# Eight wide products of constants ahead of the scale section's sums, and VectorE scales the activations of odd k

### What is the reference?

```python
mod = jnp.dot(jax.nn.silu(c), w_ada) + b_ada
shift1, scale1, gate1, shift2, scale2, gate2 = jnp.split(mod[:, None, :], 6, axis=-1)

h = rms_norm(x, norm1_w) * (1.0 + scale1) + shift1
proj = jnp.dot(h, w_in)
...
merged = gate_dn * jnp.dot(y_dn, w_dn_proj) + gate_sw * jnp.dot(y_sw, w_swa_proj)
x = x + gate1 * jnp.dot(merged, w_out)

h = rms_norm(x, norm2_w) * (1.0 + scale2) + shift2
u = jnp.square(jax.nn.relu(jnp.dot(h, w_mlp_in)))
x = x + gate2 * jnp.dot(u, w_mlp_out)
```

### Which lines change?

TensorE gets eight products of 512 columns, `ones` by the first four blocks of `le`, between the sums of section 0 and those of section 1. The first four wait for partial sum 29, the other four for partial sum 30 (of 32). Their result goes to a bank that is not in use and nobody reads it. For odd k ScalarE writes `act_hi` straight from `xs` in one activation, and VectorE computes `scaled` itself with one `tensor_scalar` before it subtracts. Even k stay as they were.

```diff
+WARM = 8
...
+    odd_scaled = sem("odd_scaled")
...
         for k in range(KT):
             if k >= 4:
                 act.wait_ge(lo_made, k - 3)
-            act.activation(scaled[k % 4][:, :], xs[:, k, :], ACT.Identity, bias=mod[:, SH1 + k:SH1 + k + 1], scale=gain[:, 0, k:k + 1]).then_inc(scaled_done, 1)
-            act.wait_ge(scaled_done, k + 1)
-            act.activation(act_hi[:, k, :], scaled[k % 4][:, :], ACT.Copy).then_inc(hi_made, 1)
+            if k % 2:
+                act.activation(act_hi[:, k, :], xs[:, k, :], ACT.Identity, bias=mod[:, SH1 + k:SH1 + k + 1], scale=gain[:, 0, k:k + 1]).then_inc(hi_made, 1)
+            else:
+                act.activation(scaled[k % 4][:, :], xs[:, k, :], ACT.Identity, bias=mod[:, SH1 + k:SH1 + k + 1], scale=gain[:, 0, k:k + 1]).then_inc(scaled_done, 1)
+                act.wait_ge(scaled_done, k // 2 + 1)
+                act.activation(act_hi[:, k, :], scaled[k % 4][:, :], ACT.Copy).then_inc(hi_made, 1)
...
         for k in range(KT):
             if k in (3, 12):
                 stream_to(1 + k // 12)
+            if k == 1:
+                dve.wait_ge(gain_done, 1)
+            if k % 2:
+                dve.tensor_scalar(scaled[k % 4][:, :], xs[:, k, :], gain[:, 0, k:k + 1], mod[:, SH1 + k:SH1 + k + 1], ALU.mult, ALU.add).then_inc(odd_scaled, 1)
+                dve.wait_ge(odd_scaled, k // 2 + 1)
             dve.wait_ge(hi_made, k + 1)
...
         ada_sum(0)
+        pe.wait_ge(le_in, 32)
+        for i in range(WARM):
+            pe.wait_ge(ada_step, 2 * KT - 3 + i // (WARM // 2))
+            pe.matmul(bank[2][:, :], ones[:, :], le[:, 0:4, :], start=True, stop=True)
         ada_sum(1)
```

### What does the profiler show before the change?

The page is one execution under the profiler, slowest core; times in us unless marked ns, Lnnn a source line. Parts: engine busy times, 40 slices in busy tenths (PEclk is TensorE's granted clock), DMA queues, the critical chain, the costliest instruction groups (busy, mean ns, idle before and its releaser), DMA issues.

```text
span 1259.5 us, 16432 instructions; the slowest of 8 cores (1243.5 to 1259.5 us)
## 1 busy us (share of the span) xinstructions
PE 1091.8 (87%) x6486; PEld 943.7 (75%) x6486; DVE 969.6 (77%) x1151; ACT 710.2 (56%) x1035; POOL 167.9 (13%) x191
## 2 busy tenths in 40 slices
PE   0430799999999998799998999989997999999997
PEld 0230678999999996697887978868775777777775
DVE  2579575889868865687787677768978888988886
ACT  0210764554444446756656566557767777777665
POOL 0000000023211112260431513400000000000000
PEclk9965699899989999899999999999998999999999
DMA  9999577689858857636455472669997999999995
GB/s 278 320 309 320 202 256 251 193 276 296 284 201 269 277 200 250 213 131 237 144 196 205 135 233 102 206 229 302 343 343 266 316 337 343 330 337 339 335 339 191
DMA packets 48316, 325.43 MB, mean 258 GB/s; under 512 B 5648, under 2 KB 6672, under 8 KB 10864
## 3 DMA queue, kind: packets, MB, share of 16 engines
q1 hardware_dynamic: 43248, 307.11, 73.2%
q0 software_dynamic: 4992, 17.27, 4.4%
HBM read 319.12 MB, written 5.24 MB: 258 GB/s over the span
## 4 chain that ended last, share of the span: by engine, by line
PE 56%; DMA 19%; DVE 15%; ACT 7%; issue 3%; SPq 0%; DVEq 0%; ACTq 0%; POOLq 0%
PE bank L1358 14%; PE bank L1359 13%; PE bank L1360 13%; DMA raw<-in_wstream_dram 8%; DMA raw<-in_adastream_dram 7%; DVE w_lo L933 6%; ACT w_hi L525 3%; DMA raw<-in_mostream_dram 3%; PE bank L1640 3%; DVE ada_acc L911 3%; PE bank L1634 3%; PE bank L1389 2%; PE bank L1618 2%; ACT scaled L552 1%; DMA raw_acc<-in_wstream_dram 1%
## 5 line engine op out<-in xcount | busy, mean ns | idle before, releaser
L933 DVE TENSOR_TENSOR w_lo<-raw,w_hi 128x1024 fp32r<-128x1024 f32 x276 | 330.9, 1230 | 87.2 <-ACT w_hi L525 85.1
L525 ACT ACTIVATE w_hi<-raw 128x1024 fp32r<-128x1024 f32 x276 | 283.3, 1056 | 137.1 <-DMA raw<-in_wstream_dram 98.3
L1358 PE MATMUL bank<-w_hi,h_hi 128*128 128x512 f32 x416 | 181.0, 435 | 13.1 <-DVE w_lo L933 9.3
L1358 PE MATMUL bank<-act_hi,w_hi 128*128 128x264 f32 (+1 forms) x640 | 188.2, 294 | 2.1 <-DVE w_lo L933 2.1
L1360 PE MATMUL bank<-act_lo,w_hi 128*128 128x264 f32 (+1 forms) x640 | 184.7, 289 | 0.0
L1359 PE MATMUL bank<-act_hi,w_lo 128*128 128x264 f32 (+1 forms) x640 | 184.3, 288 | 0.0
L911 DVE SCALAR_TENSOR_TENSOR ada_acc<-raw,csilu,ada_acc 128x2048 f32<-128x2048 f32 x63 | 147.9, 2348 | 34.8 <-DMA raw<-in_adastream_dram 33.5
L1359 PE MATMUL bank<-w_hi,h_lo 128*128 128x512 f32 x416 | 168.6, 405 | 0.0
L1360 PE MATMUL bank<-w_lo,h_hi 128*128 128x512 f32 x416 | 167.9, 404 | 0.0
L1358 PEld LDWEIGHTS bank<-act_hi,w_hi 128*128 128x128 f32 x640 | 125.5, 196 | 3.4 <-issue 2.6
L1359 PEld LDWEIGHTS bank<-act_hi,w_lo 128*128 128x128 f32 x640 | 125.6, 196 | 1.1 <-issue 0.3
(11 more groups left out here) (296 smaller groups left out, 1978.3 us busy)
## 6 DMA issues: line engine op xcount, KB each, us to landing
raw<-in_wstream_dram SPq DMA_DIRECT2D x123, 1024.0 KB, 10.0
raw<-in_adastream_dram SPq DMA_DIRECT2D x80, 1024.0 KB, 9.0
raw_acc<-in_wstream_dram SPq DMA_DIRECT2D x25, 1024.0 KB, 15.7
raw_late<-in_wstream_dram SPq DMA_DIRECT2D x24, 1024.0 KB, 16.3
raw<-in_mostream_dram SPq DMA_DIRECT2D x15, 1024.0 KB, 14.9
raw_late<-in_mostream_dram SPq DMA_DIRECT2D x9, 1024.0 KB, 17.2
raw<-in_adalast_dram SPq DMA_DIRECT2D x8, 1024.0 KB, 6.1
raw_acc<-in_mostream_dram SPq DMA_DIRECT2D x8, 1024.0 KB, 15.9
```

The lines of the kernel that those rows point to most:

```text
L525: act.activation(w_hi[q % 4][:, :], raw[buffer(pos)][:, half * PIECE:(half + 1) * PIECE], ACT.Copy).then_inc(hi_done, 1)
L933: dve.tensor_tensor(w_lo[q % 4][:, :], raw[buffer(POS_W[w])][:, half * PIECE:(half + 1) * PIECE], w_hi[q % 4][:, :].bitcast(FP32), ALU.sub ...
L1358: pe.matmul(out, a_hi, b_hi, start=first, stop=False)
```

### What were the times without the change?

| | |
|---|---|
| median of 3 runs | 1259.35 us (1259.08 to 1261.55) |
| the profiled execution | 1261.26 us |
| its span, slowest core (core 2) | 1259.5 us |
| spans of the eight cores | 1243.5 to 1259.5 us |
| busy in the span: PE / DVE / ACT / POOL | 87% / 77% / 56% / 13% |

### What was predicted before the run?

The prediction took TensorE itself as the bound from the first weight product on. An earlier first product (1.9 us) plus a removed slot wait (0.6) made 2.5 us, giving 1256.8 us, range 1255.3 to 1258.3.

### Faster or slower?

Run time stayed within half a per cent, down by 0.48%.

The changed kernel took 1256.17 us against 1261.8 us for the kernel before, medians of eight executions each on one chip. The ratio is 0.9952, 95% interval 0.9934 to 0.997: 6.0 us faster, between 3.8 and 8.3. The ratio leaves out three of the changed kernel's eight executions, which took 1288 to 1353 us with a lower granted clock on some cores; the other five have a median of 1255.5 us. The forecast was a gain of 2.5 us to 1256.8. The time hit is partly luck, since eight executions put the kernel before 2.5 us above the three that I had. The direction and the range held, the size did not: more than half of the gain was not in my sum.

A forecast was written before the change was run, and what follows sets the result against it.

The forecast's parts named there:

- The first weight product 1.9 us earlier: Scale section: wide products raise the clock for the sums, bringing the first weight product 1.3 to 2.2 us forward.
- rival 4: Wide products before the scale sums: clock does not rise, sums start 3.7 us late; slower, 1262.4 us; chance 0.07.
- rival 3: Scale sums: clock falls as they start or ramps late in them; only 0.64 us gained, 1258.7 us; chance 0.18.
- The clock is down again at the first weight product: Gap after the scale sums: clock falls, so the 5.2 us ramp is paid as before; no gain, within 0.6 us.
- Rival 2: Gap before the first weight product: clock outlives it, 2.6 us more, 5.1 us in all, 1254.2 us; chance 0.08.
- ScalarE's loop is not the path: Loop over k: ScalarE's part gets 5.4 us shorter, but TensorE is the bound and does not ask for it earlier.
- Rival 1: Loop over k: ScalarE's loop is the path, its 5.4 us add to 2.2, about 7.6 us won, 1251.8 us; chance 0.07.
- 0.6 us for one wait for a weight slot: TensorE at 182.94 us: the fifth slot's transfer starts about 6 us earlier and removes the wait, gaining 0.64 us.
- "A shift is handed on" from 183 us: After 183 us: TensorE stays busy and paces the next transfers, so the earlier gain carries to the end unchanged.

The follow-up runs named there:

- the second comparison: The changed kernel run again, unaltered, later on another chip, against the kernel before: ratio 0.9957 (0.9943 to 0.9971).

### Why was the prediction right, and where its size was off?

**The first weight product 1.9 us earlier: right.** It is 2.0 us in the mean, and 1.5 on core 2, from which the number was worked out. The records of the wide product started 0.85 and 0.43 us apart, the clock rose 4.4 us after their start on core 2, and they ended before the sums could start, so rival 4 is out. The sums took 3.75 us in the mean, so the clock outlived them on seven of the eight cores, which I had only half believed; in the second trace of the same kernel it was five. So the fall within the sums, which I had given to rival 3, does occur, but it came too late there to cost anything. ScalarE's own split, held by the transfer of w1, was the end of the gain, as forecast.

**The clock is down again at the first weight product: right.** Half clock behind it is 4.26 us, where it was 4.37. Rival 2 did not occur. Here "TensorE: Matmul & The Clock Gate", section "HAM oscillation — how this bites in real kernels", of the Trainium skill holds: bursts parted by waits for data pay the ramp anew, and the trace agrees, with 0.66 as the mean clock of the gap and 0.50 behind it. Products in the gap itself made the half clock shorter (2.8 us).

**ScalarE's loop is not the path: right.** It was 5 us shorter and TensorE did not start the small projection 5 us earlier. Rival 1 is out: odd k alone gained 0.5 us.

**0.6 us for one wait for a weight slot: mis-sized.** This step failed in its size. What the odd k remove is 1.6 to 2.1 us. I read one core and its one bracket, 0.48 us at 182.94, as "the one place at which TensorE then waits". It is in front of w6. On that same core the first products of w4, w5 and w7 were late as well, and all four cost 1.56 us. The row that I called the most important, 35.99 of 36 us busy, cannot show that, since the records of TensorE reach over each other. The other cores have up to four brackets each, 0.89 us in the mean of eight. The mechanism, an earlier release of the fourth slot's split and so of the fifth slot's transfer, is the one that I gave: on core 2 ScalarE gets that slot 38.5 us after the start of the sums, where it was 43.5, and its transfer starts 6.0 us earlier counted from there, as forecast.

**"A shift is handed on" from 183 us: wrong for the next 55 us.** My sum had nothing there. The stretch took 56.2 and 55.0 us in two executions of the kernel before and 53.9 and 54.0 in two of the changed one, because a wait behind slot 13's transfer grows and shrinks with it, and the clock falls there on some cores and not on others. The wait of 2.07 us was in the trace of before, behind the stretch that I had looked at. From the unit sums on the step is right.

**The sum.** 2.0 + 1.8 + 2.3 = 6.1 us of the two traces, or with the mean of three traces without wide products (55.7 us) and the changed kernel's two (54.0) in the third stretch, 2.0 + 1.8 + 1.7 = 5.5 us. The times say 6.0 and, in the second comparison, 5.4.

The agreement is partly luck as well: 1.5 of the 2.3 us of the third stretch come from 2.95 us of half clock, of which the second trace of the kernel before has only 1.02 us.

**What stays open.** Why slot 13's transfer takes 0.7 us less in the mean of the traces with wide products, and not with the odd k alone, is not shown. Its issue stands at the same distance from the small projection (8.26 us behind its last product) in all of them. Two cores whose transfers stood 2.5 us apart had shorter ones than two that stood together (6.9 and 5.9 us on cores 0 and 1 of the changed kernel, 7.6 and 8.1 on cores 2 and 3). Over the 32 pairs of neighbours (0 and 1, 2 and 3, and so on, each core's time counted from its own start) in eight traces, the pairs whose transfers start further apart tend to have shorter ones (correlation -0.6). That points to traffic of the neighbour, but it was not tried by itself. Nor is it shown why the odd k alone, with 1.6 us won by the small projection, show only 0.5 in the time; that is within its interval.

### What carries over to other kernels?

If a short, needed piece of TensorE work stands behind a long wait and does not itself hold the clock, spare products during the wait can nearly halve its time. Eight that ended right where it starts did so here, four that ended 2.5 to 4.3 us ahead won nothing, and only as much is won as the next engine is not held by something else. Read an engine that bounds the kernel by the starts of its instructions, not by its busy time: four late starts on one core cost 1.56 us, of which the idle times showed 0.48. And read all cores, since each execution has another slowest one. And a shift is handed on only where nothing waits for a transfer; look one stage further than the change for the next such wait.

### What did the runs show of the hardware?

- A run of 16 products with one moving column did not hold TensorE's clock: behind eight wide products it stayed up through the sums on seven of eight cores in one trace and five of eight in another, and fell within them on the rest (sums of 3.9 to 4.8 us); behind four it fell ahead of them on five cores and in their first 0.6 us on three.
- Around the unit sums the clock fell with and without a wait of TensorE ahead: in the changed kernel on core 4, which did not wait there, from 237.4 to 244.3 us, behind the unit sums; on core 2 of the kernel before, 1.8 us after the end of a wait of 2.07 us, from 241.1 to 254.8 us. So half clock there is not the price of the wait alone.
- TensorE's records overlap at full clock (0.39 us long, 0.23 us from start to start), so a start 0.28 us late at 186.12 us on core 2 of the kernel before left no idle time of its own in the timeline.
- VectorE's `tensor_scalar` with two columns as scalars took 0.55 us for 528 floats, where I had taken 0.4. The two-tensor form took 0.71. By the Trainium skill, "VectorE: DVE Perf Modes", section "The perf-mode tier table (the rule you actually need)", the first form runs at twice the rate on float data in SBUF; the measured pair shows less than that at this size. By the rows it is the fixed part: with one column as scalar 2048 floats took 1.28 us, 0.73 more than 528 with two, so about 0.48 ns a float; the two-tensor form took 1.22 us for 1024 (the splits of weights), 0.51 more than for 528, so about 1.0 ns a float. As estimates from these rows, 0.30 and 0.16 us of the 0.55 and 0.71 are fixed.

```profile
L984 DVE TENSOR_TENSOR act_lo<-scaled,act_hi 128x528 fp32r<-128x528 f32 x16 | 10.9, 706 | 3.5 <-ACT act_hi L559 3.3
...
L981 DVE TENSOR_SCALAR scaled<-xs,gain,mod 128x528 f32<-128x528 f32 x8 | 4.4, 550 | 0.0
```

The rows are the groups of VectorE in the changed kernel, core 2, from 100 to 200 us; the last columns are busy time, mean length in ns, and idle time before. VectorE's waits for ScalarE in this loop went from 9.1 us to 3.5.
